# Scaled rows of layer B in buffers of their own, and another order of the first loads, in a two-layer gated trunk on eight cores

### Which function is being tuned?

```python
def trunk(x, ...):                      # x: 8 sequences of 2048 x 1024, float32
    for layer in (0, 1):
        h = rms_norm(x, norm_w[layer])
        y = chunked_sgu_mixer(h, ...) if layer == 0 else rglru_mixer(h, ...)
        x = x + y
    return rms_norm(x, norm_f_w)

def chunked_sgu_mixer(h, ...):          # layer A
    u, v, g = split(h @ w_in, 3)        # 1024 -> 3 x 2048
    v = layer_norm(gelu(v))
    s = (tril(w_s) mixes v over 128 positions, per group) + b_s
    return (gelu(u) * s * silu(g)) @ w_out

def rglru_mixer(h, ...):                # layer B
    xb, g = split(h @ w_in, 2)          # 1024 -> 2 x 1536
    xc = conv4(xb)                      # causal, per channel
    r, i = sigmoid(xc @ gate_a + b_a), sigmoid(xc @ gate_x + b_x)
    a = exp(-8 * r * softplus(-lam))
    h = scan(a, sqrt(1 - a * a) * i * xc)
    return (h * silu(g)) @ w_out
```

### What does the change do?

1. Layer B's blocks 0 to 2 scale their row tiles into a new tile `xsB` of 16 KB at `at_at`, over AT, AQ and the first two THI, and no longer in place. TensorE transposes from there. The scale waits no longer for the spill. In block 0 it waits for the last transposes of layer A's block 1 (from `xs0`, which overlaps), in blocks 1 and 2 for the last y product of layer B's block before (`s_y`).
2. SyncE, ahead of its loads into `xa` for the next block, waits for the four scales (`s_xs`) and the four spills in place of the last transposes.
3. At the start SyncE issues row tiles 0 to 3 without a wait. GpSimd issues v's chunk 1 behind the first power, chunk 2 behind the third and chunk 3 behind the fourth.

```diff
@@ -355,6 +355,7 @@
     xs0 = Region(at_at + 8192).take("xs0", [128, 4, D], F32)
+    xsB = Region(at_at).take("xsB", [128, 4, D], F32)
@@ -515,6 +516,8 @@
             return xs0[:, j, :].rearrange("p (q n) -> p q n", q=4)
+        if kind == "B":
+            return xsB[:, j, :].rearrange("p (q n) -> p q n", q=4)
         return rows(kind, tb, j)
@@ -536,8 +539,8 @@
-        if kind == "B" and tb > 0:
-            return xa[:, dk // 2, j * 256 + dk % 2 * 128:j * 256 + dk % 2 * 128 + 128]
+        if kind == "B":
+            return xsB[:, j, dk * 128:(dk + 1) * 128]
         return xa[:, 1 + j, dk * 128:(dk + 1) * 128]
@@ -614,10 +617,8 @@
-        load("A", 0, 1)
-        load("A", 0, 2)
-        w.wait_ge(d_x[1], 16)
-        load("A", 0, 3)
+        for j in range(1, 4):
+            load("A", 0, j)
@@ -626,7 +627,9 @@
-                transposed("B", s - 1, 3)
+                w.wait_ge(s_xs, norm_q("B", s - 1) + 4)
+                for q in range(4):
+                    w.wait_ge(d_sp[q], 16 * s)
@@ -743,13 +746,15 @@
-        for i in range(2):
-            load_vw(i)
+        load_vw(0)
         w.wait_ge(s_const, 2)
-        for j in range(4):
-            norm_rstd("A", 0, j, 1)
-        for i in range(2, 4):
-            load_vw(i)
+        norm_rstd("A", 0, 0, 1)
+        load_vw(1)
+        norm_rstd("A", 0, 1, 1)
+        norm_rstd("A", 0, 2, 1)
+        load_vw(2)
+        norm_rstd("A", 0, 3, 1)
+        load_vw(3)
@@ -1088,9 +1093,10 @@
+            elif kind == "B" and tb:
+                w.wait_ge(s_y, NCB * tb)
             elif kind == "B":
-                for t in range(4):
-                    w.wait_ge(d_sp[t], 16 * (tb + 1))
+                w.wait_ge(s_T, 2 * norm_q("A", 1) + 8)
             e.activation(out=scaled(kind, tb, j), in_=rows(kind, tb, j), func=AF.Identity,
```

### Where does the old version spend its time?

How to read it: one execution, slowest core, us unless ns; L and a number is a source line. 1 busy time by engine, 2 the same in 40 slices (tenths; PEclk the granted TensorE clock), 3 DMA queues, 4 the chain that set the end, 5 groups by cost and what they waited for, 6 DMA issues and landing times.

```text
span 853.4 us, 14814 instructions; the slowest of 8 cores (842.3 to 853.4 us)
## 1 busy us (share of the span) xinstructions
PE 775.4 (91%) x4638; PEld 458.6 (54%) x4708; DVE 566.2 (66%) x855; ACT 479.1 (56%) x744; POOL 369.0 (43%) x357
## 2 busy tenths in 40 slices
PE   3999889898998999899998999899999899898793
PEld 1544469443444477466543468565644457764472
DVE  1376542367678773456699685365779794679987
ACT  4333430555767764345765974537477766378852
POOL 3205431104566654103565665302475654325572
PEclk9999999999999999899999999999999999999997
DMA  9999999998479799698979789977988882900004
GB/s 174 182 154 172 198 155 184 175 162 114 69 132 184 112 168 181 124 180 114 152 119 210 139 141 179 174 175 116 136 120 164 181 157 68 148 2 1 2 26 173
DMA packets 100012, 117.69 MB, mean 138 GB/s; under 512 B 2400, under 2 KB 94432, under 8 KB 99936
## 3 DMA queue, kind: packets, MB, share of 16 engines
q0 software_dynamic: 78816, 79.43, 66.6%
q1 hardware_dynamic: 21120, 37.30, 13.9%
HBM read 181.48 MB, written 14.68 MB: 230 GB/s over the span
## 4 chain that ended last, share of the span: by engine, by line
PE 58%; DVE 18%; issue 9%; DMA 9%; ACT 4%; POOL 1%; DVEq 1%; ACTq 0%; POOLq 0%; SPq 0%
PE ps L916 13%; PE ps L894 11%; PE ps L883 9%; PE ps L941 7%; PE ps L963 6%; PE ps L933 5%; DVE XC L1453 5%; DMA x<-xa 4%; PE ps L868 3%; DMA stg<-a_pk 3%; PE ps L975 3%; DVE THI L1511 2%; DVE GU L1411 2%; DVE TH L1407 2%; DMA vw<-a_pk 2%
## 5 line engine op out<-in xcount | busy, mean ns | idle before, releaser
L894 PE MATMUL ps<-hTA,stg 128*128 128x512 bf16 x1002 | 230.8, 381 | 10.0 <-DVE TH L1407 5.4
L894 PEld LDWEIGHTS ps<-hTA,stg 128*128 128x128 bf16 x1024 | 98.7, 98 | 125.2 <-issue 15.1
L789 POOL TENSOR_TENSOR vn<-TH,GU 128x512 bf16<-128x512 f32 x64 | 86.4, 1350 | 127.0 <-DVE TH L1418 126.9
L916 PE MATMUL ps<-stg,vn 128*128 128x256 bf16 x1024 | 117.2, 275 | 2.3 <-POOL vn L789 2.3
L1453 DVE SCALAR_TENSOR_TENSOR XC<-ps,par_sb,XC 128x511 f32<-128x511 f32 x144 | 107.8, 748 | 15.9 <-DVE XC L1453 0.9
L916 PEld LDWEIGHTS ps<-stg,vn 128*128 128x128 bf16 x1024 | 100.5, 98 | 17.0 <-issue 2.8
L933 PE MATMUL ps<-hTB,winB 128*128 128x512 bf16 x364 | 87.5, 379 | 7.2 <-DVE XC L1453 4.7
L941 PE MATMUL ps<-hTB,winB 128*128 128x512 bf16 x377 | 88.3, 382 | 0.4
L697 POOL DMA_DIRECT2D stg<-a_pk x56 | 52.2, 935 | 78.9 <-PE ps L883 38.1
L804 POOL TENSOR_TENSOR AQ<-AT 128x512 f32<-128x512 f32 x42 | 48.6, 1173 | 65.2 <-ACT AT L1115 65.2
L1374 DVE BATCH_NORM_STATS2 stats<-vn 128x6 f32<-128x512 bf16 x64 | 42.4, 685 | 51.2 <-ACT vn L1143 51.1
(11 more groups left out here) (127 smaller groups left out, 1191.3 us busy)
## 6 DMA issues: line engine op xcount, KB each, us to landing
stg<-a_pk POOLq DMA_DIRECT2D x56, 1024.0 KB, 13.9
xa<-x SPq DMA_DIRECT2D x32, 512.0 KB, 9.5
stg<-b_out POOLq DMA_DIRECT2D x12, 768.0 KB, 11.9
x<-xa SPq DMA_DIRECT2D x12, 512.0 KB, 10.5
winB<-b_in POOLq DMA_DIRECT2D x4, 1536.0 KB, 33.6
out<-xa SPq DMA_DIRECT2D x12, 512.0 KB, 7.4
vw<-a_pk POOLq DMA_DIRECT2D x4, 1024.0 KB, 20.3
xs<-x SPq DMA_DIRECT2D x4, 512.0 KB, 8.2
```

Of the source, the lines that this page charges most:

```text
L789: e.tensor_tensor(out=vn[:, :, cc * 128:(cc + 1) * 128], in0=TH[cc % 2][:, :].rearrange("p (j t) -> p j t", j=4), in1=GU[cc % 2][:, :].rea ...
L894: ins = e.matmul(b[:, :], lhsT=wt[:, h, dk, n0:n0 + 128], rhs=hTA[:, dk, :], start=(dk == 0), stop=(dk == 7))
L916: ins = e.matmul(b[:, j2 * 256:(j2 + 1) * 256], lhsT=vn[:, j, cc * 128:(cc + 1) * 128], rhs=wt[:, cc, :], start=(cc == 0), stop=(cc == NCA ...
```

### How fast was the old version?

| | |
|---|---|
| median of 3 runs | 850.53 us (850.52 to 852.58) |
| profiled execution | 854.99 us |
| its span, slowest core (core 2) | 853.4 us |
| spans of the eight cores | 842.3 to 853.4 us |
| mean granted TensorE clock, core 2 | 0.982 |
| busy, share of the span | TensorE 91%, VectorE 66%, ScalarE 56%, GpSimd 43% |
| SyncE's spills, x<-xa | 12 of 512 KB, median 10.5 us to landing |

### What happened to the run time?

The edit saved 1.4% of the run time.

The changed kernel takes 838.6 us (median of 4 runs, 838.06 to 840.11) against 850.52 us for the kernel before on the same chip (4 runs, 847.37 to 852.58). The ratio is 0.9861, 95% interval 0.984 to 0.9883: 1.4% faster. The profiled execution took 838.70 us, 16.3 less than that of before (854.99).

The account below looks back on a forecast made before the run. Bound by TensorE's plain work, plus pauses behind the spills x<-xa. 854.99 - 14.3 (places) - 0.5 (start) = 840.2; from the median 835.7; between these 838.5 us was taken, range 833.0 to 845.0, chance 0.72.

Parts of the forecast that it names:

- The chain's reading, the wait as the cause: Where layer B's blocks 0 to 2 begin, ScalarE's scale waits 15.8 us for spills x<-xa, TensorE's transposes 8.8 us behind it.
- 5.2 us at every place: At layer B's three block starts, TensorE's time from six v units to last transposes falls to 5.21 us.
- 14.3 us: Gain at core 2's three places, 4.48, 7.04 and 2.78, from removing the scale's wait for the spills.
- second reading of the prediction: If the profiled execution was slower because its pauses were, the median run ends with the other cores near 840 us.
- The low clock above all: At core 2's places, 5.5 of the 14.3 us is what surrounds the waits, mostly TensorE's low clock after idling.
- The start, 0.5 us: New order of first loads fills a hole in the DMA engines' share; 0.5 us gained, bounds 0.8 gain and 4.2 loss.
- The new waits cost nothing; cover of B's weights: Scale's new waits cost nothing by queue order; weights for layer B's first x tile land 1.9 us early at worst.
- The wait at 107.58 no shorter by more than 0.5: Sign of being right: TensorE's 3.0 us wait for a weight chunk at 107.58 shrinks by at most 0.5 us.
- (1): Rival: part of the gain goes back to weight loading at the first places; 843 to 847, say 845 us; chance 0.14.
- (2): Rival: scale or transposes meet another wait that ends when the spill did; 850 us; chance 0.05.
- (3): Rival: granted clock falls over the whole span with pauses gone; 859.5 us at a fall of 0.025; chance 0.04.
- (4): Rival: more than forecast, as pauses left alone (SyncE's loads, a start coming through whole) add up; 831 us; chance 0.05.

Follow-up runs that it names:

- e5: Changed kernel, its scale still writing xsB but waiting for the four spills again in layer B's blocks 0 to 2: 855.59 us, ratio 1.0000 to the kernel before.
- e1: Kernel before with only the buffer xsB and its waits, the start as before: 841.09 us, ratio 0.9885.
- e7: Changed kernel, but SyncE's next loads wait for row tile 3's transposes again, and for the spills: 843.13 us, ratio 0.9838 to the kernel before.
- e9: The changed kernel run once more on a later chip: 839.28 us, ratio 0.9884 to the kernel before.
- e11: Kernel before with only xsB and its waits, old start, run again on the later chip: 838.14 us, ratio 0.9868.
- e6: Kernel before plus 12 useless matmuls ahead of row tile 0's transposes at each of the three places: 852.61 us against 855.36, ratio 0.9958.
- e12: Changed kernel plus the same 12 useless matmuls at each place: 847.78 us, ratio 0.9967 to the kernel before; the changed kernel there took 839.28.
- e4: Kernel before with only GpSimd's v chunks issued later, behind the first, third and fourth powers; rows as before: 852.05 us, ratio 1.0007.

### Why was the prediction right, and where not?

The forecast was 838.5 us, 1.4% faster; 838.6 came.

- **The chain's reading, the wait as the cause.** Right. The scale starts 0.15 us (153.66 against 152.48 + 1.03) behind the power, no wait for x<-xa is left, and with the wait put back the gain is gone (e5).
- **5.2 us at every place.** Right on all cores and at full clock: 5.22 at core 2's first and third. The mean of a place is 15.68 or 15.69 us. Core 4's undisturbed place in the old trace was the measure.
- **14.3 us.** Right for core 2 of that execution, and mis-sized for a median run. The mean core had 10.1. The profiled execution's core 2 had the longest places of the eight. It had 4.2 us more to lose than the mean core, of the 6.5 by which its span lay above the mean span, and the execution lay 4.5 above the median. So the second reading of the prediction ("if the profiled one was slower because its pauses were") fits better, though no median execution was traced, and the 835.7 of the first, which took 14.8 us from the median, was 2.9 too low. The execution's own sum was 840.2; the profiled one after took 838.7. A forecast chosen between two routes came out closer than either, which is luck in the last microsecond or two. The other side of it is that the time of the slowest of eight cores falls by more than the mean one's places: 11.9 us between the medians against 10.1. On the three later chips the slowest core's span falls by 0.6 to 1.9 us more than the mean core's in e1, e7, e9 and e11.
- **"The low clock above all".** Right in kind for core 2. For the mean core what surrounds the waits is 2.9 of 10.1, in part a 0.5 or less that stood behind every pause, and 16 of 24 places had no slow matmuls behind them. e6 and e12 show the size.
- **The start, 0.5 us.** The step that failed: it took the hole in the DMA engines' share as time that the first v unit could win. The fourth row tile did come 3.3 us sooner, but the first v unit did not wait for it; what the v units wait for is their own queue of weights, and the third chunk, which did stand behind that row in GpSimd's order, landed no sooner for being issued 5.6 us sooner. Measured: 1.0009 for the new start alone, 1.0005 and 1.0007 for its halves. Of the bounds, 0.8 gained and 4.2 lost, neither came. The rule cited there from the Trainium skill (DMA: Bandwidth & Descriptors, section Queues, rings and completion order), that a chunk behind another in one queue takes no turn from the rows, fits: holding the chunks back is worth nothing (e4). But the early fourth row, to which that rule left 0 to 0.8, is at 0 too.
- **The new waits cost nothing; cover of B's weights.** Right. Neither y products nor the transposes of layer A's block 1 hold a scale, and the x tile at 166.18 waits for nothing.
- **Nothing for SyncE's earlier loads.** Right within what can be measured (e7). The new wait of VectorE for rows of x, 4.0 to 6.9 us on cores 1, 2, 4 and 5, was not foreseen; it lies off the chain.
- **The wait at 107.58 no shorter by more than 0.5.** Missed on core 2, where it is 1.8 us and not 3.0:

```profile
106.10 3.61 PE L899 MATMUL ps<-hTA,stg 128*128 128x512 bf16 x16 [1.83 <-DMA stg<-a_pk]
```

In the mean over the eight cores this wait is 1.4 us before, and 0.9 and 1.6 in the two profiles of the changed kernel. It differs as much between two profiles of one kernel, and was no sign of anything.
- **The rivals.** No weight loading took the gain back (1). No other wait came in (2). The mean clock is 0.983 to 0.994 (3). Nor was there more than forecast (4).

What stays open is what sets the scatter in block 0, up to 2 us between executions of one chip and some 3 between chips; it is larger than the start's terms, and no run here was made for it. Open is also what decides, behind a pause of 2.6 to 3.5 us, whether the matmuls are slow.

### What carries over to other kernels?

Where an instruction writes in place over what a store still reads, look for tiles that are idle just then and write there. Price it by a place of the same kind that had no pause, on whichever core has one. When only the profile of the slowest core is at hand, its pauses can be the worst of eight, as here: take the mean core's for the sum, and expect a little more than that from the slowest. A transfer that lands earlier is worth nothing unless someone's wait ends with it.

### What was not expected of the hardware?

Twelve useless matmuls at each of three places, 7.8 us of TensorE work, made the kernel faster by 0.4% (0.2 to 0.6). They lay in a pause and kept the matmuls behind it at the upper level, and they evened out the cores. With the pause gone they cost 7 to 8 us. And near equal pauses, of 2.92 and 3.13 us on two cores of one execution, were followed by v units of 1.89 and of 3.24 us, and a pause of 3.53 us by one of 1.89.
